# Six stores of an expert's rows become two, and three waits around the end of an expert stage move

## The edit

```diff
-        Y_STORES = 6
+        Y_STORES = 2
...
                     if layer == 0 and n == A_BLOCKS - 2:
                         sp.wait_ge(V["og_ready"], NT)
+                    if layer and n == RAW:
+                        sp.wait_ge(E["x_loaded3"], outputs_loaded(0, 3))
                     load(src, layer * L_BLOCKS + n)
...
                 act.wait_ge(G["over_ended"], layer + 1)
                 y_out(E, I + NE - 1)
+                act.wait_ge(E["y_stored"], 16 * Y_STORES * (NE - 1) * (layer + 1))
...
                     pool.wait_ge(E["y_out"], I + i)
-                    for n in range(2):
-                        pool.dma_start(table[bass.ds((i - 1) * CAP, HALF), D // 2 * n:D // 2 * (n + 1)],
-                                       y2[HALF * n:HALF * (n + 1), 0:D // 2]).then_inc(E["y_stored"], 16)
-                    for n in range(4):
-                        pool.dma_start(table[bass.ds((i - 1) * CAP + HALF, REST), D // 4 * n:D // 4 * (n + 1)],
-                                       y2[REST * n:REST * (n + 1), D // 2:D - 2 * P]).then_inc(E["y_stored"], 16)
-                pool.wait_ge(E["y_stored"], 16 * Y_STORES * (NE - 1) * (layer + 1))
+                    first = (i - 1) * CAP
+                    pool.dma_start(table[bass.ds(first, HALF), :].rearrange("t (n c) -> n t c", n=2),
+                                   y2[:, 0:D // 2]).then_inc(E["y_stored"], 16)
+                    pool.dma_start(table[bass.ds(first + HALF, REST), :].rearrange("t (n c) -> n t c", n=4),
+                                   y2[:, D // 2:D - 2 * P]).then_inc(E["y_stored"], 16)
...
                 over_loop(pool, layer, tile)
                 pool.sem_inc(G["over_ended"], 1)
+                pool.wait_ge(E["y_stored"], 16 * Y_STORES * (NE - 1) * (layer + 1))
                 for n, (i, k) in enumerate(COMBINE):
```

## The program it belongs to

```python
for layer in range(DEPTH):
    h = h + mixer(layer, rms_norm(h, ...))              # GLA, then stick-breaking attention
    t = rms_norm(h, m_norm[layer]).reshape(B * S, D)
    h = h + hier_moe(t, ...)                            # for each of 16 experts e:
    #   hdn = silu(t @ w_gate[e]) * (t @ w_up[e]);  y += combine[:, e:e+1] * (hdn @ w_down[e])
return rms_norm(h, final_norm)
```

## Where the time went without the edit

| what | value |
|---|---|
| median of 3 runs | 1162.67 us |
| the profiled execution, its own time | 1160.75 us |
| its span in the trace | 1158.8 us |
| granted TensorE clock, mean | 0.975 |
| TensorE busy | 1078.2 us (93%) |
| VectorE, ScalarE, GpSimd busy | 509.0, 282.2, 263.9 us |
| HBM, mean over the span | 244 GB/s |

### Profiler output for the unedited kernel

One profiled execution on the slowest core, in us unless ns is written; L12 is line 12 of the kernel. 1 busy time (PEld: TensorE's weight loads), 2 busy tenths in 40 slices (PEclk: granted clock), 3 DMA queues, 4 the chain that ended last, 5 costly groups with the idle time before them and its releaser, 6 DMA issues.

```text
span 1158.8 us, 17936 instructions
## 1 busy us (share of the span) xinstructions
PE 1078.2 (93%) x7473; PEld 648.5 (56%) x7473; DVE 509.0 (44%) x939; ACT 282.2 (24%) x459; POOL 263.9 (23%) x373
## 2 busy tenths in 40 slices
PE   6999999999999999995999997998989999999991
PEld 5688876774444443443788876776854443334430
DVE  3464238445533333325422346774346333333327
ACT  4541434320000000013332125674220000000012
POOL 1200021005333442213000004431015444331231
PEclk9999999999999999997999998999999999999996
DMA  8553100648999999997122310004059999999965
GB/s 317 132 170 110 37 1 6 237 194 322 421 421 422 422 422 424 422 413 288 37 75 107 109 37 1 1 1 163 37 216 415 422 420 422 422 424 422 423 245 200
DMA packets 68699, 283.24 MB, mean 244 GB/s; under 512 B 15048, under 2 KB 15216, under 8 KB 44064
## 3 DMA queue, kind: packets, MB, share of 16 engines
q1 hardware_dynamic: 47440, 239.32, 51.4%
q0 software_dynamic: 15232, 38.69, 9.1%
q10 hardware_dynamic: 5968, 4.40, 1.1%
HBM read 259.96 MB, written 22.41 MB: 244 GB/s over the span
## 4 chain that ended last, share of the span: by engine, by line
PE 77%; DVE 7%; DMA 5%; issue 4%; POOL 4%; ACT 2%; POOLq 0%; ACTq 0%; SPq 0%; DVEq 0%
PE ps L1789 41%; PE ps L1463 10%; PE ps L1464 10%; PE ps L1465 10%; DMA w_f<-in_m_w_up 2%; POOL xn_r L2190 1%; PE ps L1691 1%; DMA xn<-output_table,pos 1%; DVE h L1350 1%; DVE raw L1398 1%; PE ps L1917 1%; DVE xn_r L1402 1%; POOL xn_r L2185 1%; POOL pad_r L2185 1%; PE ps L1606 1%
## 5 line engine op out<-in xcount | busy, mean ns | idle before, releaser
L1789 PE MATMUL ps<-w_f,s_f 128*32 128x256 f32 (+1 forms) x1536 | 173.0, 451 | 2.6 <-issue 1.8
L1789 PE MATMUL ps<-raw,s_f 128*32 128x256 f32 (+1 forms) x1536 | 173.9, 452 | 1.3 <-DVE s_f L1150 1.3
L1789 PE MATMUL ps<-xT_f,s_f 128*32 128x256 f32 (+1 forms) x1344 | 149.4, 451 | 0.0
L1164 DVE TENSOR_TENSOR pad<-pad,ps 128x256 f32<-128x256 f32 x32 | 13.5, 421 | 294.8 <-ACT pad L764 294.8
L1789 PEld LDWEIGHTS ps<-raw,s_f 128*32 128x32 f32 (+1 forms) x1536 | 66.8, 119 | 102.8 <-issue 81.6
L1789 PEld LDWEIGHTS ps<-w_f,s_f 128*32 128x32 f32 (+1 forms) x1536 | 69.0, 119 | 95.4 <-issue 69.2
L1789 PEld LDWEIGHTS ps<-xT_f,s_f 128*32 128x32 f32 (+1 forms) x1344 | 59.5, 119 | 92.2 <-issue 72.1
L907 DVE SCALAR_TENSOR_TENSOR w_lo<-raw,gainT,w_hi 128x512 fp32r<-128x512 f32 x88 | 60.3, 747 | 114.1 <-ACT w_hi L572 114.1
L1174 DVE STREAM_TRANSPOSE s_f<-pad 32x128 f32<-32x128 f32 x256 | 103.0, 402 | 4.1
L1463 PE MATMUL ps<-w_hi,xT_hi 128*128 128x512 f32 x240 | 97.7, 407 | 7.5 <-DVE xT_lo L950 3.2
L2149 POOL DMA_DIRECT2D output_table<-pad x60 | 33.4, 561 | 301.6 <-ACT pad L770 290.8
(11 more groups left out here) (290 smaller groups left out, 1475.5 us busy)
## 6 DMA issues: line engine op xcount, KB each, us to landing
raw<-in_m_w_down SPq DMA_DIRECT2D x28, 1024.0 KB, 19.8
w_f<-in_m_w_down SPq DMA_DIRECT2D x28, 1024.0 KB, 20.7
xT_f<-in_m_w_gate SPq DMA_DIRECT2D x26, 1024.0 KB, 17.4
xT_f<-in_m_w_up SPq DMA_DIRECT2D x26, 1024.0 KB, 19.9
raw<-in_m_w_gate SPq DMA_DIRECT2D x18, 1024.0 KB, 7.3
raw<-in_m_w_up SPq DMA_DIRECT2D x18, 1024.0 KB, 9.9
w_f<-in_m_w_gate SPq DMA_DIRECT2D x18, 1024.0 KB, 17.4
w_f<-in_m_w_up SPq DMA_DIRECT2D x18, 1024.0 KB, 20.1
```

The lines of the kernel that those rows point to most:

```text
L1789: ins = te.matmul(ps[rows * n:rows * (n + 1), bank + kind, 0:width // parts], stationary(k, kind), weights(k, parts, n), start=k == 0, sto ...
```

## A guess before measuring

It took TensorE and the weight stream to bound the expert stages, with serial waits at both ends; 3.5 us from layer 0's end and 2.2 from layer 1's made 5.7, so 1162.67 - 5.7 = 1157.0 us, range 1153.5 to 1160.3.

## On the chip

New time over old: 1.0661, so slower.

The changed kernel takes 1239.7 us (median of 9 runs, 1227.52 to 1246.02) against 1162.53 us before (10 runs): the ratio is 1.0661, with a 95% interval of 1.0625 to 1.0697. One of the nine runs, 1246.02 us, was in a slower state and does not count in the ratio. The profiled execution has a span of 1232.4 us against 1158.8.

A forecast was written before the change was run, and what follows sets the result against it.

The forecast's parts named there:

- the stores run beside them, so there I expect next to nothing: Inside the expert stages TensorE and the weight stream are nearly full with stores alongside; next to no change expected.
- Two of twice and four times the size I put at 1.4 to 2 us together: GpSimd's issue of an expert's stores: 3.03 us for six, 1.4 to 2 for two, freeing 1.0 to 1.6 us.
- the landing was taken to come earlier with it: At the stage ends, gathers start sooner thanks to fewer stores: 0.8 us in layer 0, 1.3 us in layer 1.
- The rival: Wider stores land later and held weight blocks come late for dense products, up to 4 us waiting: about 1165; slower 0.04.
- The terms for the two ends: From stores, branch and gathers at the expert stages' ends: 3.5 us saved in layer 0, 2.2 us in layer 1.
- about half of that gap to the branch: Of 1.73 us from last landing to first gather in layer 1, about half is GpSimd's branch; 0.9 us saved per end.
- The second gather's piece: Layer 0's end: 6.70 us against 5.33 in layer 1; held back weight loads should return that 1.4 us and a little more.
- The delay of those blocks: Held back weight blocks are wanted only some tens of microseconds later, so delaying them should cost nothing.

## Afterwards

### Why the prediction was wrong

The forecast was 1157.0 us, 5.7 less than before, with a range of 1153.5 to 1160.3 and a chance of 0.04 for slower; the changed kernel took 1239.7 us.

**The main cause.** The two new stores have destinations with only 2 and 4 entries in the outermost dimension, and each moves over a small part of the 16 DMA engines: at the end of layer 1, where little else uses them, at most six packets of 4 KB were under way at one time but for 0.13 us of 6.75, where the six stores reached 16 and more. Beside the weight stream both stores had landed, that is, raised their semaphore in full, only 17.2 us after the second one's issue (median). With the copy and the first issue ahead of it that is some 19 us, more than the 15.8 us that an expert took. There is one tile for the outputs, so ScalarE's copy of the next expert's outputs waits for the landing, 380.6 us in 27 waits, and TensorE behind it. The two expert stages grew by 72.2 us. With the same two stores and the destination's dimensions merged to 128 entries outermost (which puts the pieces of an expert's rows in other places of the table) the kernel took 1155.1 us; with the six stores put back and all else as changed, 1158.7; with the two stores alone in the kernel before, 1239.9.

**The step that failed: "the stores run beside them, so there I expect next to nothing".** For the expert stages the prediction took from the profile that stores were off the path. That was so with a landing well inside an expert's time: the copy never waited for one. It did not ask how long a new store would take to land, nor what its slack was. The slack was 15.8 us less the copy and the first issue, some 13.8 us from the second issue, and the landing took 17.2; every change of the transfer's shape should have been held against it.

**The step behind it: the stores were sized by GpSimd's issue alone.** "Two of twice and four times the size I put at 1.4 to 2 us together" was right as issue: 0.80 + 0.69 us. But the landing was taken to come earlier with it, and where the engines were otherwise idle it went from 4.2 us after the first issue to 9.2. Nothing in the sum looked at the order of the destination's dimensions, which the diff shows.

**The rival named a wrong price.** The strongest way to the other side was that the wider stores would land later, priced at 1165 us through late dense weights. The late landing came; its price was paid in 27 waits between one expert and the next, not once at a stage's end, and the dense weights were not late: from layer 0's first sum to layer 1's first copy it took 359.2 us after and 359.7 before.

**What held.** The terms for the two ends were 3.5 us for layer 0 and 2.2 for layer 1. With the two stores spread over the engines the way from the last copy to the first sum became 3.85 and 3.08 us shorter, and the kernel 7.6 us faster than before (1162.7). The moved waits alone, with six stores, brought 4.0 us: the branch is out of the way, and the first gather of layer 0 starts 0.27 us after the landing in place of 1.97. The prediction put about half of that gap to the branch, 0.9 us at each end; nearly all of it went, and layer 1's end became 1.46 us shorter by the moved waits alone. The second gather's piece took 5.43 us in place of 6.70, probably because the held back weight blocks leave the engines to the gathers; that was not tested alone. The delay of those blocks cost nothing that shows.

**Contention as a second, smaller cost.** With two output tiles in turn and the narrow stores kept, the kernel took 1180.5 us. The copies no longer waited for stores, but in layer 0's expert stage the chain ran through weights that landed 24 to 29 us after their issue, and the stages were still 7.2 and 6.6 us longer than before. So the narrow stores also hold up the weight stream; most of the loss, 59.2 us, was the wait for the single tile.

### What to carry to other kernels

When several transfers are merged into one, look at the outermost dimension of both sides before the count of issues: with 2 and 4 entries there the two merged stores of the last expert had landed 9.2 us after the first issue, against 4.2 for the six that they replaced; with 128 it was 2.7. A store that is off the path is off it by a slack, here some 13.8 us of an expert's 15.8, as there is only one tile for the outputs; write that slack beside the new landing time. And a gain at two stage ends of some 6 us is small beside a cost that every step of a loop pays.

### What the runs showed of the hardware that was not expected

- GpSimd's issue also depends on the destination's shape. The store of 256 KB took 0.877 us (median) with 2 entries outermost and 0.589 with 128, that of 128 KB 0.726 with 4 and 0.576 with 128; the pieces were the same. A store of 64 pieces took 0.561 and one of 32 pieces 0.498.
- The narrow stores bring tiny packets: the count of packets under 512 B is 29448 in the changed kernel and 13128 with 128 entries outermost, 16320 more or 544 for each of 30 experts. By the trace's list they are 448 of 8 B and 96 of 16 B for an expert, and the data go in 64 packets of 4 KB for the larger store and 32 for the smaller. If 2 and 4 engines carry the data, that is 32 and 8 packets for each of them, and 448 = 14 x 32 and 96 = 12 x 8: as many tiny packets for each of the engines left over. So the counts fit 2 and 4 engines exactly. What the tiny packets carry is not shown.
- The time to land beside the weight stream varies: from one expert's copy to the next it took the changed kernel between 10.3 and 23.3 us, though each stores the same bytes. Which engines a narrow store gets is not in the trace, so this stays open.
